# Work beside the projections of a hybrid SSD, neighbourhood and grouped-query attention model with experts: gate and scan norm, rotary work, modulation, first low parts

## What was changed

Four places are changed. The modulation's products take the float32 weights as they are, with no split; the 2048 columns of a piece go to four groups of 32 columns of TensorE's array, one result of two rows for each. The stream, the norm's gains and the squares for layer 0's first norm are loaded and computed in the same stage. V's projection moves from the stage of Q and K to that of the gate z; the gate, the squares and the scan's norm are done there, beside V's products, and a stage of transposes alone follows. In layer 1 K and V are projected first; K's norm and rotation and those of the first half of Q's heads are done beside Q's products. The experts' first five low parts are made by VectorE at the start of the experts' stage and not by GpSimd in the router's, and pieces 7 to 11 are loaded in the experts' stage. The helper `rotate` is the old `rope` in place, on half of the heads; `norm_views` names the buffers. The core of the diff:

```diff
+    rows = [k.r23[32 * j:32 * j + 2, 0:I * CH] for j in range(J)]
+    pieces = [(i, kk) for i in range(I) for kk in range(KD)]
     with k.stage() as block:
         @block.sync
         def _(sp):
+            def load(c):
+                i, kk = pieces[c]
+                layer, col = divmod(i * 2048, MOD)
+                sp.dma_start(slots[c % R], io["w_mod"][layer][kk * P:(kk + 1) * P, col:col + 2048])\
+                    .then_inc(w_in[c % R], 16)
+            def store(i):
...
+            for c in range(4):
+                load(c)
...
+            for c in range(4, len(pieces)):
+                if c >= R:
+                    sp.wait_ge(used, J * (c - R + 1))
+                load(c)
+                if c == KD + R:
+                    store(0)
+                    sp.dma_start(k.h[:, 0:LT, :], io["x"][0].rearrange("(t p) d -> p t d", p=P)).then_inc(stream_in, 16)
+                    sp.dma_start(k.h[:, LT:NT, :], io["ctx"][0].rearrange("(t p) d -> p t d", p=P)).then_inc(stream_in, 16)
+                if c == 2 * KD + R:
+                    store(1)
+                    sp.wait_ge(stored[0], 16 * J)
+                    sp.dma_start(g, io["norm1_g"][0:1, :].to_broadcast([P, D])).then_inc(gains_in, 16)
+                    for cond in range(2):
+                        sp.dma_start(gains[:, cond, :], k.mod_row(cond, 0, 1)).then_inc(gains_in, 16)
+                        sp.dma_start(shifts[:, cond, :], k.mod_row(cond, 0, 0)).then_inc(gains_in, 16)
+                if c == 3 * KD + R:
+                    store(2)
...
+            pe.wait_ge(silu_ok, 1)
+            for c, (i, kk) in enumerate(pieces):
+                pe.wait_ge(w_in[c % R], 16 * (c // R + 1))
+                if i >= 2 and kk == 0:
+                    pe.wait_ge(taken, J * (i - 1))
+                for j in range(J):
+                    pe.matmul(k.ps[32 * j:32 * j + 2, i % 2 * J + j, :], c_cols[:, kk:16:8],
+                              slots[c % R][:, j * CH:(j + 1) * CH], start=(kk == 0), stop=(kk == KD - 1)).then_inc(used, 1)
...
+            act.wait_ge(stream_in, 32)
...
+            for t in range(NT):
+                link(act.activation(junk, k.h[:, t, :], ACT.Square, accum_out=stat[:, 0, t:t + 1]))
+            act.activation(stat[:, 1, :], stat[:, 0, :], ACT.Sqrt, bias=k.eps, scale=1.0 / D).then_inc(root, 1)
...
+            for i in range(I):
+                dve.wait_ge(used, J * KD * (i + 1))
+                for j in range(J):
+                    part = rows[j][:, i * CH:(i + 1) * CH]
+                    dve.tensor_tensor(part, k.ps[32 * j:32 * j + 2, i % 2 * J + j, :], part, ALU.add).then_inc(taken, 1)
...
+                    for cond in range(2):
+                        dve.scalar_tensor_tensor(out=gains[:, cond, :], in0=gains[:, cond, :], scalar=1.0, in1=g,
+                                                 op0=ALU.add, op1=ALU.mult).then_inc(gain_ready, 1)
...
-            for i in range(3 if turning else T):
+            for i in range(0 if prepared else 3 if turning else T):
...
-            dve.wait_ge(g_in, 16)
-            if mod:
-                dve.wait_ge(mod_in, 64)
-                for cond in range(2):
-                    dve.scalar_tensor_tensor(out=gains[:, cond, :], in0=gains[:, cond, :], scalar=1.0, in1=g,
-                                             op0=ALU.add, op1=ALU.mult).then_inc(gain_ready, 1)
-            if mod:
+            if not prepared:
+                dve.wait_ge(g_in, 16)
+                if mod:
+                    dve.wait_ge(mod_in, 64)
+                    for cond in range(2):
+                        dve.scalar_tensor_tensor(out=gains[:, cond, :], in0=gains[:, cond, :], scalar=1.0, in1=g,
+                                                 op0=ALU.add, op1=ALU.mult).then_inc(gain_ready, 1)
+            if mod and not prepared:
                 dve.wait_ge(gain_ready, 2)
...
+            if p.aside:
+                p.aside(which, eng, c, taken)
...
-def gate_projection(k, v, x):
+def gate_projection(k, v, x, n):
     w = k.io["ab_w_in"][0]
     groups, dsts = [], []
     for c in range(2):
         token_major_group(x, pieces_of(w, O_Z + c * 512, 512, 2), 512, range(NT), groups, dsts,
-                          lambda t, c=c: v["z"][:, t, c * 512:(c + 1) * 512], engine="s")
...
-    nc = k.nc
+                          lambda t, c=c: (v["z"][:, t, c * 512:(c + 1) * 512], ACT.Silu), engine="s")
+    for c in range(2):
+        token_major_group(x, pieces_of(w, O_V + c * 512, 512, 2), 512, range(NT), groups, dsts,
+                          lambda t, c=c: (n["v"][:, t, c * 512:(c + 1) * 512], ACT.Copy), engine="s")
...
+    def load_gain(sp, sem):
...
+    def on_scalar(act, t):
+        act.wait_ge(gated, t + 1)
+        act.activation(junk, v["y"][:, t, :], ACT.Square, accum_out=stat[:, 0, t:t + 1]).then_inc(squared, 1)
+        act.wait_ge(squared, t + 1)
+        act.activation(stat[:, 1, t:t + 1], stat[:, 0, t:t + 1], ACT.Sqrt, bias=k.eps, scale=1.0 / D).then_inc(root, 1)
+    def norm(dve, t):
+        y = v["y"][:, t, :]
+        dve.wait_ge(root, t + 1)
+        dve.reciprocal(stat[:, 2, t:t + 1], stat[:, 1, t:t + 1]).then_inc(rooted, 1)
+        dve.wait_ge(rooted, t + 1)
+        dve.scalar_tensor_tensor(out=y, in0=y, scalar=stat[:, 2, t:t + 1], in1=g, op0=ALU.mult, op1=ALU.mult)
+    def aside(which, eng, c, taken):
+        t = c - first
+        if which == "s" and 0 <= t < NT:
+            on_scalar(eng, t)
+        if which == "v":
+            if 0 <= t < NT:
+                eng.wait_ge(taken["s"], 2 * NT)
+                eng.tensor_tensor(v["y"][:, t, :], v["y"][:, t, :], v["z"][:, t, :], ALU.mult).then_inc(gated, 1)
+            if 1 <= t <= NT:
+                norm(eng, t - 1)
...
+    return Product(k, "z", groups, rings(k, "z", k.work_at + 18432, 3, k.work_at + 6144, 3), evacuate,
+                   extra=load_gain, finish=store_v, aside=aside)
...
+        @block.tensor
+        def _(pe):
+            for t in range(NT):
+                if t >= 4:
+                    pe.wait_ge(lo_ok, t - 3)
+                for kk in range(KD):
+                    tr = pe.transpose(k.ps[:, 2 * (t % 4) + kk // 4, (kk % 4) * P:(kk % 4 + 1) * P],
+                                      y[:, t, kk * P:(kk + 1) * P], k.ident)
+                tr.then_inc(turned, 1)
...
+            for t in range(NT):
+                act.wait_ge(turned, t + 1)
+                act.activation(parts[0][:, :, t * P:(t + 1) * P], turned_ps(t), ACT.Copy).then_inc(hi_ok, 1)
...
-                dve.tensor_tensor(v["y"][:, t, :], v["y"][:, t, :], z[:, t, :], ALU.mult)
-        @block.gpsimd
...
-                pool.tensor_tensor(v["y"][:, t, :], v["y"][:, t, :], z[:, t, :], ALU.mult)
...
+            for t in range(NT):
...
     w = k.io["ab_w_in"][0]
     groups, dsts = [], []
-    for c in range(2):
-        token_major_group(x, pieces_of(w, O_V + c * 512, 512, 2), 512, range(NT), groups, dsts,
-                          lambda t, c=c: (n["v"][:, t, c * 512:(c + 1) * 512], False, False))
...
             sp.dma_start(k.slots.rearrange("(p n) w -> p n w", p=P), fill).then_inc(r["filled"], 16)
-            for i in range(RAW, RAW + SPLIT):
-                sp.wait_ge(lo_g, i - RAW + 1)
-                load_piece(k, layer, r, sp, i, seq[i])
...
-            for i in range(SPLIT):
-                pool.wait_ge(hi_ok, i + 1)
-                pool.tensor_tensor(r["low"][i], r["raw"][i], r["high"][i].bitcast(F32), ALU.subtract).then_inc(lo_g, 1)
...
-            for i in range(RAW + SPLIT, len(seq)):
+            for i in range(RAW, len(seq)):
...
+            low("wg", 0, 0)
+            low("wg", 0, 1)
+            low("wu", 0, 0)
             low_rows_T(0)
+            low("wu", 0, 1)
+            low("wg", 1, 0)
...
+def rotate(dve, link, g, r, x, heads, a, t):
...
+    parts = [g["tmp"][:, b * 256:b * 256 + heads * n].rearrange("p (h n) -> p h n", h=heads) for b in range(4)]
+    x1, x2 = x[:, :, 0:n], x[:, :, n:HD]
+    for b, xx in enumerate((x1, x2, x1, x2)):
+        link(tt(parts[b], xx, r["tables"][:, a, b, t].unsqueeze(1).to_broadcast([P, heads, n]), ALU.mult))
+    link(tt(x1, parts[0], parts[1], ALU.subtract))
+    return tt(x2, parts[2], parts[3], ALU.add)
+def rope_q(dve, link, g, r, c, t):
+    x = r["q"][:, t, 8 * c:8 * c + 8, :]
+    link(dve.tensor_tensor(x, x, r["sum_q"][c][:, t].unsqueeze(2).to_broadcast([P, 8, HD]), ALU.mult))
+    return rotate(dve, link, g, r, x, 8, 0, t)
...
     groups, dsts = [], []
+    token_major_group(x, pieces_of(w, 1024, 512, 2), 512, range(NT), groups, dsts, lambda t: g["kv"][:, t, :], engine="v")
     for c in range(2):
         token_major_group(x, pieces_of(w, c * 512, 512, 2), 512, range(LT), groups, dsts,
-                          lambda t, c=c: g["q"][:, t, c * 512:(c + 1) * 512])
...
+    def on_scalar(act, c, taken):
+        if c == 3:
+            act.wait_ge(taken["v"], NT)
```

(164 more changed lines are left out.)

192 lines of the change are left out of this document (84 added, 108 removed).

## The program it belongs to

```python
m = (silu(c) @ w_mod[i] + b_mod[i]).reshape(6, 1024)     # and mc from c_ctx: 2 x 12288 values over both layers
xn = rmsnorm(h, norm1_g[i]) * (1 + m[1]) + m[0]          # 512 latent tokens, 256 context tokens, 1024 channels
# layer 0
z, xBC, dt, q, k, v = split(xn @ ab_w_in)
y_ssd = rmsnorm(ssd_scan(conv(xBC), dt) * silu(z), ssm_norm_g)
h = h + m[2] * (concat(y_ssd, neighbourhood_attention(q, k, v)) @ ab_w_out)
# layer 1
q, k, v = split(xn @ gqa_w_in)                           # 16 query heads, 4 key heads, 64 wide
q = rope(rmsnorm(q, q_norm)); k = rope(rmsnorm(k, k_norm))
h = h + m[2] * (attention(q, k, v) @ gqa_w_out)
# after either: 32 experts, router picks a group of 4, then 2 experts of it for each token
h = h + m[5] * moe(rmsnorm(h, norm2_g[i]) * (1 + m[4]) + m[3])
```

## Baseline

| | before |
|---|---|
| time, median of 3 (lowest to highest) | 3143.61 us (3143.24 to 3146.08) |
| the profiled execution, its time | 3143.55 us |
| its span in the profile | 3141.8 us |
| TensorE busy with matmuls | 2601.5 us (83%) |
| VectorE busy | 1989.0 us (63%) |
| ScalarE busy | 1552.8 us (49%) |
| GpSimd busy | 804.5 us (26%) |
| bytes moved by DMA | 578.74 MB, mean 184 GB/s |
| modulation: ScalarE takes its last three pieces of 1 MB at | 149.48, 152.13, 154.84 us, waiting for each load |
| modulation: last result row out of PSUM | 162.76 us |

### Profiler output for the unedited kernel

How to read it: one execution, slowest core, us unless ns; L and a number is a source line. 1 busy time by engine, 2 the same in 40 slices (tenths; PEclk the granted TensorE clock), 3 DMA queues, 4 the chain that set the end, 5 groups by cost and what they waited for, 6 DMA issues and landing times. The chain is left out here.

```text
span 3141.8 us, 31642 instructions
## 1 busy us (share of the span) xinstructions
PE 2601.5 (83%) x12180; PEld 1989.4 (63%) x12180; DVE 1989.0 (63%) x2162; ACT 1552.8 (49%) x1757; POOL 804.5 (26%) x342
## 2 busy tenths in 40 slices
PE   6959878759997778569999998284997499999993
PEld 2338666547885446558888886273445388888882
DVE  6841587533224773768988775627664688887773
ACT  5631252221113552347777775323552177777772
POOL 0000055010001110235665553000000355655531
PEclk9969766879999889679999999596999599999996
DMA  8930021111224112449999994401001589999992
GB/s 306 368 113 22 23 91 51 54 54 67 88 54 77 16 11 94 178 164 382 370 368 381 372 372 187 181 28 40 1 1 64 188 323 356 367 379 370 359 351 99
DMA packets 167063, 578.74 MB, mean 184 GB/s; under 512 B 45044, under 2 KB 59996, under 8 KB 117756
## 3 DMA queue, kind: packets, MB, share of 16 engines
q1 hardware_dynamic: 147839, 555.65, 48.7%
q0 software_dynamic: 19072, 21.05, 2.0%
HBM read 579.13 MB, written 43.63 MB: 198 GB/s over the span
## 5 line engine op out<-in xcount | busy, mean ns | idle before, releaser
L1963 ACT ACTIVATE expert_parts<-expert_raw 128x2048 fp32r<-128x2048 f32 x374 | 714.3, 1921 | 150.3 <-PE ps L1797 150.0
L1856 DVE TENSOR_TENSOR expert_parts<-expert_raw,expert_parts 128x2048 fp32r<-128x2048 f32 x310 | 752.1, 2466 | 46.5 <-ACT expert_parts L1963 46.5
L1797 PE MATMUL ps<-expert_parts,expert_rows_T 128*128 128x512 f32 x3072 | 746.4, 398 | 4.7 <-DVE expert_rows_T L2015 4.7
L1797 PEld LDWEIGHTS ps<-expert_parts,expert_rows_T 128*128 128x128 f32 x3072 | 574.6, 189 | 140.4 <-DVE expert_rows_T L2015 5.5
L1797 PE MATMUL ps<-expert_parts,expert_hidden_T 128*128 128x512 f32 x1536 | 365.9, 394 | 7.5 <-issue 7.5
L1797 PEld LDWEIGHTS ps<-expert_parts,expert_hidden_T 128*128 128x128 f32 x1536 | 292.1, 190 | 70.9 <-issue 7.9
L1856 POOL TENSOR_TENSOR expert_parts<-expert_raw,expert_parts 128x2048 fp32r<-128x2048 f32 x64 | 304.8, 4762 | 22.4 <-ACT expert_parts L1963 20.6
L1819 POOL DMA_INDIRECT pairs<-expert_rows,misc x64 | 112.1, 1752 | 503.5 <-ACT expert_rows L1983 503.5
L1813 POOL DMA_INDIRECT expert_rows<-rows,misc x64 | 175.5, 2743 | 78.4 <-DVE misc L1698 36.7
L399 PE MATMUL ps<-const,work 128*128 128x128 f32 x224 | 53.5, 419 | 137.7 <-DVE work L373 92.5
L1797 PE MATMUL ps<-mod_parts,cond_parts 128*2 128x512 f32 x576 | 137.6, 402 | 17.9 <-DVE mod_parts L544 17.9
(11 more groups left out here) (342 smaller groups left out, 4581.5 us busy)
## 6 DMA issues: line engine op xcount, KB each, us to landing
expert_raw<-in_moe_w_gate_dram SPq DMA_DIRECT2D x128, 1024.0 KB, 6.9
expert_raw<-in_moe_w_up_dram SPq DMA_DIRECT2D x128, 1024.0 KB, 7.4
expert_raw<-in_moe_w_down_dram SPq DMA_DIRECT2D x128, 1024.0 KB, 8.1
mod_raw<-in_w_mod_dram SPq DMA_DIRECT2D x48, 1024.0 KB, 6.5
naqkv_raw<-in_ab_w_in_dram SPq DMA_DIRECT2D x24, 512.0 KB, 3.7
work<-pairs SPq DMA_DIRECT2D x20, 512.0 KB, 9.2
work<-cums SPq DMA_DIRECT2D x24, 384.0 KB, 4.4
work<-mods SPq DMA_DIRECT2D x12, 512.0 KB, 8.3
```

The lines of the kernel that those rows point to most:

```text
L1797: mm = pe.matmul(out, stat[a], move[b], start=(first and i == 0), stop=(last and i == 2))
L1856: return eng.tensor_tensor(r["low"][i % SPLIT], r["raw"][i % RAW], r["high"][i % SPLIT].bitcast(F32), ALU.subtract)
L1963: act.activation(r["high"][i % SPLIT], r["raw"][i % RAW], ACT.Copy).then_inc(hi_ok, 1)
```

## On the chip

Faster: a run takes 3.1% less time than it did.

The changed kernel takes 3045.49 us, median of 4 runs (3045.28 to 3046.21); on the same chip the kernel before took 3144.56 us, median of 4 (3143.24 to 3146.08). The ratio is 0.9685, with a 95% interval of 0.9668 to 0.9702: 3.1% faster, 99 us. The span in the profile went from 3141.8 to 3043.5 us.

A forecast was written before the change was run, and what follows sets the result against it. TensorE was taken to bound the products, with the change acting where it waits. Gains of 20 + 16 + 26 + 34 = 96 us from 3143.6 gave 3048 us, range 3030 to 3072.

The forecast's parts named there:

- The routers: Router, both layers: VectorE's 48-element operations no longer slowed by GpSimd's low parts; 17 us gained in each layer, 34 in both.
- That later loads cost nothing: Experts' stage: loading pieces later costs nothing, since that stage waits for TensorE.
- Modulation and first norm: Start of the program: stage ends 6 us earlier, first norm loses its 16.14 us wait for gains; 20 us in all.
- the pieces already came 2.7 us apart, at the pace of the loads: Modulation's end: pieces already came at the loads' pace, so 48 pieces end little earlier; stage's end put 6 us earlier.
- the forecast of "little": Modulation: 48 pieces with 5.7 MB of stream and gains among them end little earlier; put at 6 us.
- The forecast's price, half: Modulation: overlapping column groups make unsplit products affordable; 64-row matmuls took 15.8 us for 64 records, against 46.5 for 96.
- Gate and scan norm: Gate and scan norm's 35 us: a transpose stage is left and z waits for its gain; 16 us gained.
- The stage of transposes that remains: Gate and scan norm: of 35 us a stage of transposes, some 15 us, is left.
- The forecast wait for the new gain: z stage: it first waits some 4 us for its new gain.
- Rotary work: Rotary stage, 54 us: some 22 us remain for Q's last half, less 2 us for gains; 26 us gained.
- VectorE has room for the rest beside Q's products: Rotary stage: VectorE can do the work other than Q's last half beside Q's products.
- The tail: Rotary stage: Q's last half needs squares, sums and four rotations of 3.3 us; some 22 us with the meeting, of 54.

## Afterwards

### Why the forecast of 3048 us came out, and where its terms were off

The forecast said 3048 us and the kernel took 3045.5. **The time came mostly from stretches in which TensorE had stood waiting for other engines:** the two routers (33.7 us, experts included), the rotary stage (20.2), gate and scan norm (19.7) and the first norm (13.9). **The other 16.8 us came from the modulation, where TensorE had been busy from its first product to its last:** its weights now need no split, and they come in rows of 8 KB instead of 2 KB; with the short rows put back all but 3.8 us of it was lost. The experts' products themselves, the longest part of the kernel, keep their period of 18.0 us. Against the terms of the forecast:

**The routers, 34 us forecast, 33.7 measured: right, and shown.** The forecast was that VectorE's tiny operations take 4.44 us instead of 0.21 only because GpSimd makes low parts at the same time. They take 0.24 us now. With GpSimd's five operations alone put back, they took 4.45 us again, each about one GpSimd operation long (4.49), TensorE's wait rose from 13.83 to 34.65 us, and the kernel took 3078 us, a third of the gain lost. The Trainium skill, page "SBUF — State Buffer", section "SBUF: two separate sides", says that the pair of ports that both engines share is locked for a whole instruction, and that the other engine then fully blocks, a VectorE operation with two SBUF inputs against a GpSimd operation that reads SBUF among the cases; by that rule a VectorE operation costs what is left of GpSimd's, and the 4.45 us agree. That later loads cost nothing held too: with the loads as the change has them and GpSimd's work put back, router and experts took 653.7 and 648.9 us in the two layers, where the kernel before took 654.2 and 648.9.

**Modulation and first norm, 20 us forecast, 30.7 measured: the failed step is that the pieces already came 2.7 us apart, at the pace of the loads, and that the stage would so end little earlier (6 us forecast; the next stage starts 16.8 us earlier).** 2.7 us was no fixed pace of the loads: it was the pace of rows of 2 KB. With 8 KB rows a piece takes 2.49 us (421 GB/s). With rows of 2 KB put back, as four transfers a piece, the pace was 2.71 us again at 387 GB/s and the next stage began 13.0 us later; that leaves 3.8 us, so for the rows that it reckoned with the forecast of "little" held. It had also taken the last pieces for the whole stage: TensorE was busy from its first product on, 2.87 us a piece, and the first product came only at 24.42 us, behind a wait of 14.18 us for the biases. What either was worth isn't shown by itself: with the short rows put back, all the rest of the change in this stage came to 3.8 us. The matmuls themselves were judged rightly: four column groups overlap, and a piece takes 1.04 to 1.89 us; with one group alone it took 3.5 us and the kernel 3079 us. The forecast's price, half, came from matmuls on 64 rows; the four groups gave 3.3 at best. The Trainium skill, page "TensorE: Matmul & The Clock Gate", section "Part 3: Packing small matmuls — row/col tiling", states speedups of 3.07 for four row groups and 2.38 for three column groups; the trace agrees that such groups overlap, with 3.3 for four column groups. The norm itself then gave 13.9 us where 14 were forecast.

**Gate and scan norm, 16 us forecast, 19.7 measured: right in mechanism, one term mis-sized.** The stage of transposes that remains is 10.2 us and not 15; its transposes run at a granted clock of 0.97 behind V's products: 48 of them took 5.65 us, where the first norm's 48 took 11.80 at 0.50. The forecast wait for the new gain, 4 us, measured 3.3. These two would give 21.5; 1.8 us were lost at a place that isn't located.

**Rotary work, 26 us forecast, 20.2 measured: the failed step is "VectorE has room for the rest beside Q's products".** It had room early in the stage (busy for 14.01 of 40 us) but not at its end, where the rotations lay. The tail was forecast well (22 us; it is 22.8, from 54.1), but the stretch from the projections' first low part to their last copy in front of it grew from 79.7 to 88.6 us, because VectorE worked almost without a gap and copied Q's halves out of PSUM late, the second some 5 us behind TensorE's last product. With those copies given to ScalarE alone, projections and rotary work took 6.5 us less, and the kernel's time was 0.9652 of the one before instead of 0.9685. The sum of this term was off too: 54 us less 22 less 2 for the gains is 30 and not 26, so the step missed by 10 us and a slip of 4 hid part of it.

**Attention gave back 5.6 us and the stage before the projections 1.6, neither forecast.** In attention the counts of all matmuls are the same, and their mean durations rose (one group from 541 to 566 ns, another from 283 to 291); the granted clock stands at 0.68 over its first 40 us, where it was 0.84. In four variants of the changed kernel, three of them with its layer 1 unchanged but for the router, attention also took 3.5 to 5.6 us longer than before. Why the clock rises later, though TensorE was busier ahead of it (19.9 of the 40 us before attention, where it was 14.0), was not tested: it stays open.

So the total was met partly by luck, because errors cancelled: +10.7 at the modulation, +3.7 at gate and scan norm, -0.3 at the routers, -5.8 at the rotary work, -7.2 for what was given back, +1.2 in small changes, 2.3 us in sum between the 96 forecast and the 98.3 of the spans.

### What to carry to other kernels

Look for stages where TensorE stands still: a microsecond of another engine's work is worth a microsecond there, and moving it beside products costs little as long as the engine that takes it has gaps at the place where the work arrives; a mean over the stage doesn't show that, so look at the end of the stage before giving the engine the copies out of PSUM too. A tiny operation that takes as long as another engine's large one is being held up by it, and removing the large one frees the small ones. A pace "of the loads" is that of their present rows: before calling it a bound, look at how long the rows are that each transfer moves.

### What the runs showed of the hardware that was not expected

- Four matmuls with 2 output rows each, on column groups at partitions 0, 32, 64 and 96, overlap: eight records in 1.04 us, where one group takes 0.43 us a record, 3.5 us for eight, so 3.3 times as fast.
- With the DMA engines full, rows of 8 KB (one transfer a piece) moved 421 GB/s and rows of 2 KB (four transfers a piece) 387, from the same source to the same buffers.
- 48 transposes straight behind products, in a stage of their own, took 5.65 us at a granted clock of 0.97; 48 behind a stage in which TensorE had waited for loads took 11.80 us at 0.50.
- At the start of the program the granted clock doesn't tell the pace of matmuls. In the variant with short rows it stands at 1.00 from 96 to 120 us, and the eight records of a piece take 1.89 us there; in the changed kernel it stands at 0.67 in the same stretch, and pieces of 1.04 us are among them. It cost nothing here, as both wait for the loads; why the two readings disagree is not known.
- Attention's clock rose later in the changed kernel (0.68 against 0.84 over its first 40 us), though TensorE had been busier ahead of it; not explained.
